# A hybrid decoder block on eight cores: a new order of norms, gates, taps and factors in the prefix tiles and in the tile after them

## What was changed

- In a prefix tile, ScalarE now squares and norms the next tile (`n1`) ahead of the gates; VectorE makes the next tile's `h` in two parts between its ropes; TensorE takes the sums for it earlier and the gates later. Before, the norm stood behind the gates.
- The convolution's taps 0 to 2 read the projection from PSUM, for two channel groups in turn (`tap`), and no longer a copy in SBUF (`xa_ext`) made by ScalarE. ScalarE copies only the last three columns (`halo`); GpSimd computes the three first columns' share from the tile before (`edges`) and adds it.
- The gate's product with the input (`gated`) goes from VectorE to GpSimd in prefix tiles, with a sigmoid for the input gate in place of a tanh.
- The square root of a tile (`factor`) is done one tile later, between the copies of the next tile's projection; the decays are done after the gates.
- In the first output tile (`first_main`) the retention's sums, norms and state, and the decays, factors, gate products and scans have a new order on ScalarE, VectorE and GpSimd.
- One DMA block conversion (`cast`) moves from the last prefix tile to the first output tile, one kept block is written later, and the ring of squares has four places in place of three.

The diff, without the smaller adaptations of semaphores:

```diff
--- before.py
+++ after.py
@@ -20,6 +20,7 @@
...
+SQ = 4
...
@@ -28,9 +29,10 @@
...
-PREFIX_CASTS = (1, 2, 3, 2)
+PREFIX_CASTS = (1, 2, 3, 1)
 
 FIRST = (0, 3, 4, 2, 1)
...
@@ -77,26 +79,21 @@
     do("v", 0, 3)
     stats("n1", 1, 5, 6, 7)
     for st in range(1, NST):
-        do("xa", st, 0)
-        do("xa", st, 1)
-        do("xa", st, 2)
-        stats("n1", st + 1, 0)
-        do("xa", st, 3)
-        stats("n1", st + 1, 1)
+        for j in range(4):
+            do("xa", st, j)
         do("kvp", st - 1, 0)
         do("k", st, 0)
-        stats("n1", st + 1, 2, 3)
+        stats("n1", st + 1, 0, 1, 2)
+        do("v", st, 0)
+        stats("n1", st + 1, 3, 4, 5, 6, 7)
+        do("k", st, 1)
         do("gate", st, 0)
-        do("v", st, 0)
-        do("k", st, 1)
-        stats("n1", st + 1, 4, 5)
+        do("v", st, 1)
         do("gate", st, 1)
-        do("v", st, 1)
-        stats("n1", st + 1, 6, 7)
+        do("k", st, 2)
         do("gate", st, 2)
-        do("k", st, 2)
+        do("v", st, 2)
         do("gate", st, 3)
-        do("v", st, 2)
         do("k", st, 3)
         do("v", st, 3)
 
...
@@ -283,6 +281,8 @@
 
     R = sb("R", [128, 3840])
     Rb = R.bitcast(BF16)
+    edge_p = R[:, 0:36].rearrange("p (a b c) -> p a b c", a=4, b=3)
+    edge = R[:, 36:48].rearrange("p (a b) -> p a b", a=4)
 
     def deep(i):
         return hidf[:, i * T:(i + 1) * T]
...
+            for j in (0, 2):
+                for t in range(3):
+                    for jj in (j, j + 1):
+                        tap_no[st, jj, t] = len(tap_no)
+        else:
+            for j in range(4):
+                for t in range(3 if st == NST else 4):
+                    tap_no[st, j, t] = len(tap_no)
+
     def conv_done(n):
 
-        return 3 * (n + 1) if n < 4 * NST + 4 else 12 * NST + 12 + 4 * (n - 4 * NST - 3)
+        return tap_no[n // 4, n % 4, 2 if n < 4 * NST + 4 else 3] + 1
+
+    def shifted_halo(par):
+
+        h = halo[:, par]
+        return bass.AP(h.tensor, h.offset, [h.ap[0], (5, 4), (1, 3), (1, 3)])
+
+    def gated_done(n):
+
+        return ("p_u", n + 1) if n < 4 * NST else ("d_u", n + 1 - 4 * NST)
 
...
@@ -1002,17 +1027,23 @@
             def xa(st, j):
                 n = 4 * st + j
                 q.wait_ge("pe_xa", n + 1)
-                if st > 0:
-
+                if st > NST:
                     q.wait_ge("d_cv", conv_done(n - 4))
-                    q.wait_ge("p_h", n - 3)
+                    q.wait_ge("p_h", n - 3 - 4 * NST)
                 if st == NST + 1:
                     q.wait_ge("a_sb", 8)
-                a.copy(out=xa_ext[j][:, 3:T + 3], in_=psum(("xa", st, j))).then_inc(sems["a_xa"], 1)
+                if st >= NST:
+                    a.copy(out=xa_ext[j][:, 3:T + 3], in_=psum(("xa", st, j))).then_inc(sems["a_xa"], 1)
+                else:
+
+                    if st >= 2:
+                        q.wait_ge("p_eg", 3 * (st - 1))
+                    last3 = xa_ext[j][:, 0:3] if st == NST - 1 else halo[:, st % 2, j, 0:3]
+                    a.copy(out=last3, in_=psum(("xa", st, j))[:, T - 3:T]).then_inc(sems["a_xa"], 1)
                 if st <= NST:
 
                     if st > 0:
-                        q.wait_ge("d_u", n - 3)
+                        q.wait_ge(*gated_done(n - 4))
                         q.wait_ge("p_xcb", n - 3)
                     elif j == 0:
                         q.wait_ge("l_ca", 16)
@@ -1026,7 +1057,10 @@
 
             def gates(st, j):
                 n, m = 4 * st + j, st - NST
-                tables(EXP, GELU)
+                if st < NST:
+                    tables(SIGM)
+                else:
+                    tables(EXP, GELU)
                 q.wait_ge("pe_gtr", n + 1)
                 if n == 0:
                     q.wait_ge("d_par", 4)
@@ -1052,8 +1086,12 @@
                     q.wait_ge("p_ya", 4 * m + j - 1)
                 else:
                     q.wait_ge("pe_o", 4 * m)
-                a.activation(out=lru3(st, j), in_=GY, func=AF.Tanh, bias=hbi[:, j:j + 1],
-                             scale=0.5).then_inc(sems["a_ti"], 1)
+                if st < NST:
+                    a.activation(out=lru3(st, j), in_=GY, func=AF.Sigmoid, bias=bi[:, j:j + 1],
+                                 scale=1.0).then_inc(sems["a_ti"], 1)
+                else:
+                    a.activation(out=lru3(st, j), in_=GY, func=AF.Tanh, bias=hbi[:, j:j + 1],
+                                 scale=0.5).then_inc(sems["a_ti"], 1)
 
             def decays(st, j):
                 n = 4 * st + j
@@ -1074,7 +1112,8 @@
                 L2 = lru2(st, j)
                 q.wait_ge("a_a2", n + 1)
                 tables(SQRT)
-                a.activation(out=L2, in_=L2, func=AF.Sqrt, bias=sixt, scale=-1.0 / 16.0).then_inc(sems["a_mu"], 1)
+                a.activation(out=L2, in_=L2, func=AF.Sqrt, bias=fourth if st < NST else sixt,
+                             scale=-1.0 / 4.0 if st < NST else -1.0 / 16.0).then_inc(sems["a_mu"], 1)
 
             def gelu(st, j):
                 m = st - NST
...
@@ -1209,34 +1248,28 @@
                         xa(0, j)
                     for j in range(4):
                         gates(0, j)
+                    tables(LN)
+                    for j in range(4):
+                        decays(0, j)
                     for c in range(8):
                         square("n1", 1, c)
+                    norm("n1", nx)
                 else:
-                    xa(st, 0)
-                    xa(st, 1)
-                    square("n1", nx, 0)
-                    xa(st, 2)
-                    square("n1", nx, 1)
-                    xa(st, 3)
-                    square("n1", nx, 2)
-                    square("n1", nx, 3)
-                    gates(st, 0)
-                    square("n1", nx, 4)
-                    square("n1", nx, 5)
-                    gates(st, 1)
-                    square("n1", nx, 6)
-                    square("n1", nx, 7)
-                    gates(st, 2)
-                    gates(st, 3)
-                norm("n1", nx)
-                for j in range(4):
-                    decays(st, j)
-                for j in range(4):
-                    factor(st, j)
+                    for j in range(4):
+                        xa(st, j)
+                        factor(st - 1, j)
+                    for c in range(8):
+                        square("n1", nx, c)
+                    norm("n1", nx)
+                    for j in range(4):
+                        gates(st, j)
+                    for j in range(4):
+                        decays(st, j)
 
             def first_main(st):
                 for j in range(4):
                     xa(st, j)
+                    factor(st - 1, j)
                 value(st, 0)
                 gelu(st, 0)
                 gates(st, 0)
@@ -1252,37 +1285,39 @@
                 value(st, 2)
                 qk(st, 1)
                 ret_square(st, 0)
+                ret_norm(st, 0)
                 state_bf16(1)
-                ret_norm(st, 0)
                 decays(st, 0)
                 gr_tanh(st, 1)
-                tables(LN)
                 value(st, 3)
                 qk(st, 2)
+                tables(LN)
                 ret_square(st, 1)
                 state_bf16(2)
                 ret_norm(st, 1)
-                decays(st, 1)
-                decays(st, 2)
                 gelu(st, 2)
                 gr_tanh(st, 2)
                 gr_tanh(st, 3)
+                qk(st, 3)
+                tables(LN)
                 ret_square(st, 2)
-                qk(st, 3)
                 state_bf16(3)
+                ret_norm(st, 2)
+                decays(st, 1)
+                decays(st, 2)
+                decays(st, 3)
                 gelu(st, 3)
-                ret_norm(st, 2)
                 ret_out(st, 0)
-                decays(st, 3)
                 raw_gate("sa", st, 0)
                 raw_gate("sa", st, 1)
-                ret_out(st, 1)
-                ret_square(st, 3)
                 for j in range(4):
                     factor(st, j)
+                ret_out(st, 1)
+                tables(LN)
+                ret_square(st, 3)
+                raw_gate("sa", st, 2)
                 ret_norm(st, 3)
                 state_bf16(4)
-                raw_gate("sa", st, 2)
                 raw_gate("sa", st, 3)
                 raw_gate("sa", st, 4)
                 ret_out(st, 2)
...
@@ -1429,13 +1464,21 @@
                 v.scalar_tensor_tensor(out=x, in0=x, scalar=gf[:, c:c + 1], in1=rstd[0], op0=ALU.mult,
                                        op1=ALU.mult).then_inc(sems["d_xf"], 1)
 
+            def tap(st, j, i):
+                k, xc = 2 - i, xc4[j]
+                if i:
+                    q.wait_ge("d_cv", tap_no[st, j, i - 1] + 1)
+                else:
+                    q.wait_ge("a_tap", 4 * st + j + 1)
```

(161 more changed lines are left out.)

5 lines of the change are left out of this document (3 added, 2 removed).

## What the kernel has to compute

```python
h = rmsnorm(x, norm1_g)
xa, ga, q, k, v, gr, sa, sb = split(h @ w_in)            # 512 x 6, 1024 x 2 columns
xa = causal_depthwise_conv(xa, conv_w, conv_b)           # width 4

# RG-LRU on xa, 512 channels
r = sigmoid(blockdiag(xa, w_r) + b_r)
i = sigmoid(blockdiag(xa, w_i) + b_i)
log_a = -8.0 * r * softplus(-lam)
a = exp(log_a)
u = sqrt(-expm1(2.0 * log_a)) * (i * xa)
state[t] = a[t] * state[t-1] + u[t]
ya = gelu(ga) * state

# retention, 8 heads of 64, chunks of 128 positions
q, k = rotary(q), rotary(k) / 8
ret = (q k^T * decay) v + q_decay * q @ S;   S = chunk_decay * S + (k * k_decay)^T v
yb = silu(gr) * head_rmsnorm(ret)

m = sigmoid(sa) * (ya @ W_A) + sigmoid(sb) * (yb @ W_B)
x = x + m @ W_out
x = x + relu(rmsnorm(x) @ W1) ** 2 @ W2
out = rmsnorm(x)
```

## Baseline

| what | before |
|---|---|
| median of 3 runs (lowest, highest) | 1133.59 (1069.21, 1195.49) |
| profiled execution, its own time | 1070.75 |
| its span on the slowest core, 7 | 1069.0 |
| spans of the 8 cores | 1063.3 to 1069.0 |
| mean granted clock of the 8 cores | 0.986 to 0.990 |
| PE busy, of the span | 1008.5 (94%) |
| DVE busy | 514.5 (48%) |
| ACT busy | 497.2 (47%) |
| POOL busy | 471.2 (44%) |
| DMA moved | 174.77 MB |
| chain that ended last | PE 76%, DVE 8%, issue 6%, ACT 4%, POOL 3%, DMA 2% |

### Its profile

One profiled execution on the slowest core, in us unless ns is written; L12 is line 12 of the kernel. 1 busy time (PEld: TensorE's weight loads), 2 busy tenths in 40 slices (PEclk: granted clock), 3 DMA queues, 4 the chain that ended last, 5 costly groups with the idle time before them and its releaser, 6 DMA issues.

```text
span 1069.0 us, 16466 instructions; the slowest of 8 cores (1063.3 to 1069.0 us)
## 1 busy us (share of the span) xinstructions
PE 1008.5 (94%) x5185; PEld 469.2 (44%) x5185; DVE 514.5 (48%) x770; ACT 497.2 (47%) x797; POOL 471.2 (44%) x482
## 2 busy tenths in 40 slices
PE   4898899699999999999999999999999999999996
PEld 1343334343444445444444454444444444444455
DVE  2879998953755324326564143355551432430024
ACT  2788885675445433334455342344553323143211
POOL 1333246465258744124388542052686330446400
PEclk9989999999999999999999999999999999999998
DMA  8899998887637765395566834773767456598632
GB/s 176 244 163 196 153 155 204 197 214 237 153 85 158 156 159 156 123 307 143 125 129 143 191 105 169 262 203 97 153 144 177 119 158 204 133 160 173 154 84 79
DMA packets 26403, 174.77 MB, mean 163 GB/s; under 512 B 2896, under 2 KB 5072, under 8 KB 6992
## 3 DMA queue, kind: packets, MB, share of 16 engines
q0 software_dynamic: 9456, 73.93, 40.8%
q1 hardware_dynamic: 16000, 93.50, 25.7%
q10 hardware_dynamic: 864, 6.29, 1.4%
HBM read 224.04 MB, written 27.26 MB: 235 GB/s over the span
## 4 chain that ended last, share of the span: by engine, by line
PE 76%; DVE 8%; issue 6%; ACT 4%; POOL 3%; DMA 2%; DVEq 0%; ACTq 0%; POOLq 0%; SPq 0%
PE psF L881 19%; PE psF L868 16%; PE psP L727 11%; PE psP L749 9%; PE psF L850 5%; PE psF L727 3%; PE psX L842 3%; PE psY L842 2%; DVE sb_R L1472 2%; PE psF L749 1%; ACT L931 1%; DVE sb_h L1422 1%; DVE sb_hid L1451 1%; PE psP L860 1%; PE psF L860 1%
## 5 line engine op out<-in xcount | busy, mean ns | idle before, releaser
L868 PE MATMUL psF<-sb_h,sb_wring 128*128 128x512 bf16 x1024 | 231.9, 379 | 2.9 <-ACT sb_rl L1196 2.6
L881 PE MATMUL psF<-sb_hid,sb_wring 128*128 128x512 bf16 x928 | 209.6, 379 | 0.0
L1931 POOL TENSOR_TENSOR sb_hid<-sb_rl 128x512 bf16<-128x512 f32 x128 | 137.7, 1078 | 127.9 <-ACT sb_rl L1196 127.7
L727 PE MATMUL psP<-sb_h,sb_wring 128*128 128x512 bf16 x608 | 151.0, 388 | 13.6 <-DVE sb_h L1422 9.4
L868 PEld LDWEIGHTS psF<-sb_h,sb_wring 128*128 128x128 bf16 x1024 | 99.7, 98 | 125.4 <-issue 6.4
L749 PE MATMUL psP<-sb_wring,sb_h 128*128 128x512 bf16 x592 | 139.8, 379 | 2.8 <-DVE sb_sgr L1536 1.7
L1196 ACT ACTIVATE sb_rl<-psF 128x512 f32<-128x512 f32 x128 | 75.9, 596 | 141.2 <-PE psF L868 112.4
L881 PEld LDWEIGHTS psF<-sb_hid,sb_wring 128*128 128x128 bf16 x928 | 88.3, 98 | 98.6
L727 PEld LDWEIGHTS psP<-sb_h,sb_wring 128*128 128x128 bf16 x608 | 59.6, 99 | 94.0 <-issue 30.0
L749 PEld LDWEIGHTS psP<-sb_wring,sb_h 128*128 128x128 bf16 x592 | 57.1, 98 | 71.8 <-issue 5.4
L1422 DVE SCALAR_TENSOR_TENSOR sb_h<-sb_x,sb_ca,sb_rstd 128x512 bf16<-128x512 f32 x88 | 62.9, 769 | 25.0 <-ACT sb_rstd L1000 25.0
(11 more groups left out here) (211 smaller groups left out, 1427.1 us busy)
## 6 DMA issues: line engine op xcount, KB each, us to landing
sb_wring<-scr SPq DMA_DIRECT2D x62, 1024.0 KB, 6.6
sb_wring<-wblk POOLq DMA_DIRECT2D x57, 1024.0 KB, 10.5
sb_x<-xt SPq DMA_DIRECT2D x10, 1024.0 KB, 12.9
scr<-sb_wring SPq DMA_DIRECT2D x10, 1024.0 KB, 23.1
scr<-wblk POOLq DMA_DIRECT2D x8, 1024.0 KB, 23.6
outT<-sb_x ACTq DMA_DIRECT2D x6, 1024.0 KB, 6.8
sb_x<-xt POOLq DMA_DIRECT2D x2, 1280.0 KB, 8.8
sb_x<-xt SPq DMA_DIRECT2D x4, 512.0 KB, 7.8
```

Source lines behind the costliest of these rows:

```text
L727: ins = pe.matmul(out, lhsT=w3[:, c, cols], rhs=h1(st)[:, c, :], start=(c == 0), stop=(c == 7))
L868: ins = pe.matmul(out, lhsT=w3[:, c, (u % 4) * 128:(u % 4 + 1) * 128], rhs=H[1][:, c, :], start=(c == 0), stop=(c == 7))
L881: ins = pe.matmul(out, lhsT=w3[:, f, :], rhs=hid[:, f, :], start=(f == 0), stop=(f == 31))
L1931: p.tensor_tensor(out=hid[:, u, :], in0=rl[u % 2], in1=rl[u % 2], op=ALU.mult).then_inc(sems["p_hid"], 1)
```

## Expected

The prediction took the prefix to be bound by the circle through `h`, with VectorE and ScalarE busy, not by TensorE. Gains of 13, 2 and 1 us less 5 in tile 0, about 12 off 1069.2, gave 1057 us, range 1044 to 1070.

## Measured

The kernel needs nearly the same time, 0.24% more.

| | before | after |
|---|---|---|
| median, us (18 runs each) | 1069.89 | 1071.72 |
| ratio, 95% interval | | 1.0024 [1.0015, 1.0032] |
| profiled execution, its own time | 1070.75 | 1071.39 |
| span on the slowest core | 1069.0 (core 7) | 1069.7 (core 0) |
| spans of the 8 cores | 1063.3 to 1069.0 | 1064.9 to 1069.7 |

A few executions of most kernels here took 20 to 180 us longer, with a lower clock on some of the cores; the medians count them and the ratios leave them out.

The account below looks back on a forecast made before the run.

Parts of the forecast that it names:

- The price of tile 0: Prefix tile 0: its eight decays, 0.80 us each, now ahead of the next tile's norm, delay it by about 5 us.
- The step from one prefix tile's `h` to the next: Prefix tiles: 28.5 us a tile instead of 32.85, a gain of 4.3 us for each of three intervals, 13 us.
- the old circle: Prefix chain: the next tile's projection waits for each `h` chunk; the new order has `h` ready earlier and breaks this.
- The price of the fourth table load: ScalarE in prefix tiles: 1.28 us more, against four full copies lost, so its work stays at 27 to 28 us.
- 2 us more in the last projection: Projection of the last of the three prefix intervals: a further gain of 2 us beside the 13 us.
- 1 us from the first output tile: First output tile: about as many table loads and a tail of the same length; 1 us gained.
- The clock of 0.91: First output tile: a granted clock of 0.91 that would recover, giving a little of the 1 us gained there.
- The way to a loss that the prediction named, DMA: Shorter prefix only turns into waits for weights in the first output tile; with tile 0's 5 us, 1073 us.

## Looking back

### Why the prediction was wrong

The prediction was 1057 us, about 1% faster, with 1044 to 1070 as the range; the kernel took 1071.72 us, 0.24% slower than before [interval 1.0015 to 1.0032]. The main cause of the outcome: in prefix tile 0 the change puts eight decays and a table load on ScalarE ahead of the squares and the norm of tile 1, and this delays everything behind it by 8 us, which is all that the new prefix order had gained by the end of `h` of the first output tile (7.6 us). With the norm put back ahead of these decays, and nothing else undone, the kernel took 1063.77 us, 0.9942 [0.9922, 0.9961] of before. Every term of the prediction's sum came out worse than predicted: tile 0 by 3.0 us, the steps by 2.5, the last projection by 4.9, the first output tile by 1.9.

- **The price of tile 0, predicted at 5 us, measured at 8.0 us.** The prediction took it from the decays' own length, which is a little over 5 (5.66 us on core 0). Left out were two things. The table load of 1.28 us came with the decays: behind the squares it was hidden while ScalarE waited for TensorE's last sums (with the norm put back, 0.36 us of that wait still follow it), and ahead of the decays it is paid in full. And a late square holds up TensorE, as the sums stand in its order ahead of two value products: it stood still for 5.42 us, came back at a granted clock of 0.50, took about 3.6 us in place of 1.9 for the next product, and freed the places for the last squares late. This made 0.9 us more, from 7.9 to 8.8 us between the first square and the norm. The same move made in the kernel before lengthened the stretch by nearly the same amount, from 9.3 to 17.05 us, and cost 4.1 us in the whole.
- **The step from one prefix tile's `h` to the next, predicted at 28.5 us, measured at 27.0, 31.1 and 30.1.** The mechanism was right as far as it went: `h` is ready early, the old circle (taps, gate products, scans, `h`, next projection) is broken, and in a step TensorE's waits for `h` shrank from 2.0 to 0.9 us. The three steps gained 10.5 us, not 13. The price of the fourth table load was counted as ScalarE's work, with room to spare; in fact a new circle formed, from decays over the next tile's copies and taps to TensorE's products, the gates and the decays again, and the load between the gates and the decays stands on it. With the norm put back in tile 0, taking this load out of each later prefix tile shortened the three steps by 2.9 us and made the kernel about 4 us faster (1060.20 against 1063.77 us).
- **2 us more in the last projection: failed, and by most.** That projection waits for the last chunk of `h`, and the change makes `h` in two halves, with VectorE's rotary of a key tile and decay of a value tile between them: 8.27 us from its start to its end in place of 5.38. About 1.9 of these 2.9 us are the work between the halves, and 1.0 is the first half itself, which took 3.76 us in place of 2.73 beside GpSimd's products. By the end of this `h` the gain of the steps is 7.6 us, not 10.5.
- **1 us from the first output tile: none.** From the end of that `h` to the MLP it took 0.9 us more; with the old order put back in it the kernel took 1072.38 us, which is no difference. Yet in the profiled execution of that kernel the old order made, on six of the eight cores, this stretch 2.5 us shorter (135.7 in place of 138.3 us), and on the other two a wait of 2.9 us for weights made it 2.1 us longer. The clock of 0.91 between 140 and 160 us did recover, to 1.00, as predicted.
- **The way to a loss that the prediction named, DMA, was not it.** It said that a shorter prefix may only turn into waits for weights in the first output tile. The DMA share fell to 0.79 and 0.87 in the stretches where it had been 0.97 and 1.05, and with the change TensorE waited for a transfer only at the very start. The time did end on the side that this argument named, 1.8 us above before, but by ScalarE's order. Such a wait did show where the first output tile had its old order, and there it took back what that order gained.

The measured sum to the MLP: +8.0 (tile 0), -10.5 (three steps), +2.9 (the divided `h`), +0.9 (output tile), +0.75 (ahead of tile 0's last gate, where the cores of one kernel differ by 4 to 5 us) makes +2.0 us.

The Trainium skill, "ScalarE: Activation LUTs", section "What ACT_TABLE_LOAD costs", gives 1283 ns for a load, which is this trace's mean, and about 1380 ns of drain beside it. The drain does not show here, and the measurement decides: on core 0 the load starts 0.02 us after the last gate and the first decay 1.29 us after the load's start. The Trainium skill, "ScalarE: Activation LUTs", section "Table sets: the hidden batching unit", has tanh in the set of exp. It is so here: with a tanh in place of the sigmoid the load between the gates and the decays is gone, and a step has three loads in place of four.

### What to carry to other kernels

Price a reordering at the fill of the pipeline as well as in its steady state: an operation moved off the steady circle can stand at the head of the first tile, where nothing hides it. When work is moved, ask whether a table load moves with it out of a wait that hid it. When work is put ahead of something that TensorE's own order waits for, add what TensorE takes longer afterwards for the slow matmuls; its still time is the same delay and is not to be added again. After one circle is broken look for the next one: count ScalarE's table loads on it, and keep the producer of what the next stage needs whole where that stage waits for its last piece.

### What the runs showed of the hardware that was not expected

- After 5.42 us without a matmul TensorE's granted clock was 0.50 from 50 to 55 us (core 0), and a product of eight matmuls took 3.6 us in place of 1.9. Of the 8.0 us of delay this and the late sums make 0.9.
- A table load of 1.28 us cost nothing with the norm put back, where it fell into ScalarE's wait for TensorE (0.36 us of waiting still followed it), and its full length ahead of the decays, where the next work was ready.
- The four products of VectorE for one half of `h` took 3.76 us where GpSimd multiplied during 2.5 us of them, and 2.72 us where it did not; in the first four a single product took 1.75 us, where the others took 0.74. GpSimd's own products took 1.62 and 1.80 us there; the one before them, which met little of this work, took 1.26. Timelines of the kernel after, core 7, VectorE and then GpSimd:

```profile
142.96 3.76 DVE L1457 SCALAR_TENSOR_TENSOR sb_h<-sb_x,sb_ca,sb_rstd 128x512 bf16<-128x512 f32 x4
...
148.50 2.72 DVE L1457 SCALAR_TENSOR_TENSOR sb_h<-sb_x,sb_ca,sb_rstd 128x512 bf16<-128x512 f32 x4
```

```profile
140.01 3.16 POOL L1920 TENSOR_TENSOR sb_R<-sb_R,sb_hid 128x512 f32<-128x512 f32 x2 [1.38 <-ACT sb_R L1090]
143.89 1.62 POOL L1920 TENSOR_TENSOR sb_gg<-sb_gg,sb_hid 128x512 f32<-128x512 f32 x1 [0.72 <-ACT sb_gg L1090]
146.05 1.80 POOL L1920 TENSOR_TENSOR sb_gg<-sb_gg,sb_hid 128x512 f32<-128x512 f32 x1 [0.54 <-ACT sb_gg L1090]
147.79 0.55 POOL L2148 DMA_DIRECT2D scr<-wblk  x1
```

The Trainium skill, "Trainium Architecture — The Big Picture", section "What this means for kernel authors", says that VectorE and GpSimd contend for a shared pair of ports under an exclusive lock; these rows agree that the two slow each other. The change moved the gate products to GpSimd beside this very `h`; no run here prices that move by itself.
